# Eight experts as one run of equal steps, with six weight slots in the expert stage instead of four

**Profile.** The page is one execution under the profiler, slowest core; times in us unless marked ns, Lnnn a source line. Parts: engine busy times, 40 slices in busy tenths (PEclk is TensorE's granted clock), DMA queues, the critical chain, the costliest instruction groups (busy, mean ns, idle before and its releaser), DMA issues.

```text
span 2517.7 us, 33172 instructions
## 1 busy us (share of the span) xinstructions
PE 2298.4 (91%) x12052; PEld 1897.3 (75%) x12052; DVE 1688.4 (67%) x1929; ACT 1197.5 (48%) x1213; POOL 130.5 (5%) x171
## 2 busy tenths in 40 slices
PE   6999999798997899999887799999899999999994
PEld 4988677577996898766676687878787777878782
DVE  6677465545545677555554787878687878788783
ACT  4443211423334444222252475667566666667671
POOL 1020100100001011010100000000000000000000
PEclk8999999898998899999997899999999999999997
DMA  7445322253555545323141598989899898989891
GB/s 253 155 156 178 103 87 79 84 167 118 169 182 165 162 154 181 115 91 122 59 151 50 214 359 305 350 315 343 288 353 328 328 328 310 338 321 360 310 346 71
DMA packets 276954, 537.98 MB, mean 214 GB/s; under 512 B 9421, under 2 KB 89357, under 8 KB 276805
## 3 DMA queue, kind: packets, MB, share of 16 engines
q1 hardware_dynamic: 273124, 526.23, 59.7%
q0 software_dynamic: 3680, 9.80, 1.3%
HBM read 532.32 MB, written 3.67 MB: 213 GB/s over the span
## 4 chain that ended last, share of the span: by engine, by line
PE 75%; issue 12%; DVE 5%; ACT 4%; DMA 3%; POOL 0%; DVEq 0%; ACTq 0%; SPq 0%; POOLq 0%
PE ps L971 34%; PE ps L974 17%; PE ps L1030 6%; PE ps L1141 4%; PE ps L1129 3%; ACT wsp L426 2%; PE ps L953 2%; DVE wsp L431 1%; PE ps L1335 1%; DMA ring<-in_w_ada 1%; PE ps L1155 1%; PE ps L1346 1%; PE ps L1015 1%; DVE dnx L1636 1%; DMA ring<-in_w_e_down 1%
## 5 line engine op out<-in xcount | busy, mean ns | idle before, releaser
L431 DVE TENSOR_TENSOR wsp<-ring,wsp 128x2048 fp32r<-128x2048 f32 x469 | 1062.6, 2288 | 245.8 <-ACT wsp L426 240.9
L426 ACT ACTIVATE wsp<-ring 128x2048 fp32r<-128x2048 f32 x469 | 891.4, 1915 | 363.5 <-PE ps L974 225.0
L971 PE MATMUL ps<-wsp,hT 128*128 128x512 f32 (+1 forms) x3456 | 797.4, 380 | 64.1 <-ACT wsp L426 48.4
L971 PEld LDWEIGHTS ps<-wsp,hT 128*128 128x128 f32 x3456 | 614.0, 193 | 187.8 <-issue 46.8
L974 PE MATMUL ps<-wsp,hT 128*128 128x512 f32 (+1 forms) x1728 | 410.5, 371 | 1.7 <-DVE wsp L431 1.4
L974 PEld LDWEIGHTS ps<-wsp,hT 128*128 128x128 f32 x1728 | 303.4, 190 | 62.2 <-DVE wsp L431 7.8
L971 PE MATMUL ps<-wsp,fT 128*128 128x512 f32 x1072 | 273.7, 401 | 22.2 <-ACT wsp L426 20.6
L971 PEld LDWEIGHTS ps<-wsp,fT 128*128 128x128 f32 x1072 | 206.2, 194 | 67.2 <-issue 22.3
L974 PE MATMUL ps<-wsp,fT 128*128 128x512 f32 x536 | 143.2, 393 | 0.4 <-DVE wsp L431 0.4
L1030 PE MATMUL ps<-hT,wsp 128*128 128x256 f32 x1152 | 142.2, 287 | 0.0
L1030 PEld LDWEIGHTS ps<-hT,wsp 128*128 128x128 f32 x1152 | 141.3, 195 | 0.0
(11 more groups left out here) (269 smaller groups left out, 1898.1 us busy)
## 6 DMA issues: line engine op xcount, KB each, us to landing
ring<-in_w_e_gate SPq DMA_DIRECT2D x112, 1024.0 KB, 7.2
ring<-in_w_e_up SPq DMA_DIRECT2D x112, 1024.0 KB, 7.0
ring<-in_w_e_down SPq DMA_DIRECT2D x112, 1024.0 KB, 6.6
ring<-in_w_in SPq DMA_DIRECT2D x60, 1024.0 KB, 5.4
ring<-in_w_ada SPq DMA_DIRECT2D x48, 1024.0 KB, 5.3
ring<-in_w_ff_gate SPq DMA_DIRECT2D x11, 1024.0 KB, 5.3
ring<-in_w_ff_up SPq DMA_DIRECT2D x11, 1024.0 KB, 5.4
ring<-in_w_ff_down SPq DMA_DIRECT2D x11, 1024.0 KB, 5.5
```

The source lines that it names most:

```text
L426: act.activation(part(u, 0), unit(u), ACT.Copy).then_inc(unit_hi, 1)
L431: dve.tensor_tensor(part(u, 1), unit(u), part(u, 0).bitcast(F32), ALU.subtract).then_inc(unit_lo, 1)
L971: mm(o, (hi, lo)[x], part(u, 0)[:, c:c + wide], start=(first and x == 0), stop=False)
```

**Starting point.**

- median of three runs: 2515.44 us
- the profiled execution: 2519.49 us, of which 2517.7 us lie between its first and last instruction (the span)
- PE busy over the span: 2298.4 us (91%)
- DVE, ACT busy: 1688.4 us (67%), 1197.5 us (48%)
- DMA: 537.98 MB, mean 214 GB/s
- expert stage, first to last weight product: about 1404 to 2476 us of the span

**Task.**

```
logits = h @ w_router;  top_v, top_i = top_k(logits, 2);  wts = softmax(top_v)
combine = sum(one_hot(top_i, 8) * wts)
for e in range(8):                       # w_e_gate, w_e_up: 1024 x 3584;  w_e_down: 3584 x 1024
    out += combine[:, e] * (silu(h @ wg[e]) * (h @ wu[e])) @ wd[e]
```

**Patch.** The ring gets two more slots for the expert stage, cut from `qreg`, with six landing counts of their own. The eight experts become one run of steps: step 0 of every expert but the first also has the down product of the expert before (block 6), so that every step has gate and up of one block and down of the block before it, and only the last expert keeps an eighth step. The hooks of `back` and `fetch` stand one step later (`back` in steps 1 to 4, `fetch` in steps 3 to 6), and `ye` waits for the units that the merged step adds. On ACT the silu waits for the gate's two units alone and stands ahead of the second down unit's `high`; DVE's `mu` waits by itself until PE is done with the four units.

```diff
+MRING = 6
+        ready_moe = [sem("moe_ready%d" % j) for j in range(MRING)]
+        more_ring = cut(qreg, 0, (MRING - RING, UNIT))
         def unit(u):
-            return ring[:, u % RING, :]
+            if u < u_moe:
+                return ring[:, u % RING, :]
+            j = (u - u_moe) % MRING
+            return ring[:, (u_moe + j) % RING, :] if j < RING else more_ring[:, j - RING, :]
...
-        def gu(f):
-            return 6 * f - 2 if f else 0
+        def expert_steps(i, u, first, last):
+            i1 = i - 1 if isinstance(i, int) else i + (-1)
+            for f in range(FB + last):
+                head = first and f == 0
+                n = u if head else u + 6 * f - 2
+                prev = None if head else (f - 1, i) if f else (FB - 1, i1)
+                yield f, n, n + (4 if f < FB else 0), prev
...
                 def hook(f):
-                    if prev and f in (0, 1, 2, 3):
-                        back(i - 1 if isinstance(i, int) else i + (-1), 1 - j, f)
-                    if next_ and f in (2, 3, 4, 5):
-                        fetch(i + 1, i + 1, 1 - j, f)
-                body(i, j, u, r, hook)
+                    if prev and f in (1, 2, 3, 4):
+                        back(i - 1 if isinstance(i, int) else i + (-1), 1 - j, f - 1, 4)
+                    if next_ and f in (3, 4, 5, 6):
+                        fetch(i + 1, i + 1, 1 - j, f - 1)
+                body(i, j, u, r, hook, not prev, not next_)
...
             def load(u, src, dst=None, i=0, per=LOOP):
-                wait_lo(sp, u - RING, i, per)
+                if u < u_moe + MRING:
+                    wait_lo(sp, u - RING if u < u_moe + RING else u_moe - 1, i, per)
+                    if u == u_moe + RING:
+                        wait_used(sp, u_out[1] + 7)
+                else:
+                    wait_lo(sp, u - MRING, i, per)
...
@@ -916,26 +940,26 @@
-                                high(act, n, r)
-                                high(act, n + 1, r)
+                                high(act, nd, r)
                             if f < FB:
-                                wait_used(act, u + gu(f) + 3, r)
+                                wait_used(act, n + 1, r)
                                 act.wait_ge(moe_v.sem, moe_v.at("mu%d" % (f - 1), 0, i) if f else moe_v.at("mu%d" % (FB - 1), 0, i - 1))
                                 omo.inc(AC(f_hs[0], ps[:, 0, :], ACT.Silu), "si%d" % f)
                                 hook(f)
+                            if prev:
+                                high(act, nd + 1, r)
...
@@ -1346,34 +1370,33 @@
-                            if f:
-                                pe.wait_ge(moe_v.sem, moe_v.at("hl%d" % (f - 1), 0, i))
+                            if prev:
+                                pe.wait_ge(moe_v.sem, moe_v.at("hl%d" % fp, 0, ip))
+                                if fp == 0:
+                                    pe.wait_ge(post_v.sem, post_v.at("ye", 0, i - 1))
...
@@ -1880,9 +1903,9 @@
-                            dve.wait_ge(unit_used, i * U_EXP + (sp_(u_moe) + U_EXP + WRING))
+                            dve.wait_ge(unit_used, i * U_EXP + (sp_(u_moe) + U_EXP + WRING + more))
...
-                                    if f == 0 and x == 1:
-                                        hook(0)
+                                    if f == 1 and x == 1:
+                                        hook(1)
...
                                 dve.wait_ge(moe_a.sem, moe_a.at("si%d" % f, 0, i))
+                                wait_used(dve, n + 3, r)
                                 omo.inc(TT(f_hid[f % 2], f_hs[0], ps[:, 1, :], ALU.mult), "mu%d" % f)
-                                if f:
+                                if f > 1:
                                     hook(f)
```

More of the change, by code:

```diff
@@ L464, in experts @@
             for f in (0, 1, 2, 3):
-                back(NEXP - 1, 1, f)
+                back(NEXP - 1, 1, f, 0)
             def second(e, x):
@@ L559, in _, with expert @@
                 else:
-                    def expert(e, u, i=0):
+                    def expert(e, e1, u, i=0, first=False, last=False):
                         we = [A[n][0, bass.ds(e, 1)].rearrange("e (k p) n -> (e k) p n", p=P)
                               for n in ("w_e_gate", "w_e_up")]
-                        wd = A["w_e_down"][0, bass.ds(e, 1)].rearrange("e (f k p) n -> (e f) p k n", p=P, k=2)
-                        for f in range(FB + 1):
+                        wd, wd1 = (None if x is None else A["w_e_down"][0, bass.ds(x, 1)].rearrange("e (f k p) n -> (e f) p k n", p=P, k=2)
+                                   for x in (e, e1))
+                        for f, n, nd, prev in expert_steps(0, u, first, last):
                             if f < FB:
@@ L917, in fetch, with body @@
                                     "ge%d" % h)
-                    def body(i, slot, u, r, hook):
-                        for f in range(FB + 1):
-                            n = u + gu(f)
+                    def body(i, slot, u, r, hook, first, last):
+                        for f, n, nd, prev in expert_steps(i, u, first, last):
                             if f < FB:
@@ L937, in body @@
                                 hook(f)
-                    experts(act, fetch, body, lambda i, slot, f: None)
+                            if prev:
+                                high(act, nd + 1, r)
+                    experts(act, fetch, body, lambda i, slot, f, more: None)
                 if l == 0:
@@ L1337, in fetch, with back @@
                             opr.inc(ins, "ga%d" % h)
-                    def back(i, slot, f):
+                    def back(i, slot, f, more):
                         g = f - 1
```

74 lines of the change are left out of this document (38 added, 36 removed).

**Estimate beforehand.** PE bounds the expert stage, with its loss at the ends of experts. Terms 66.0 + 3.0 + 1.4 = 70.4 us off the profiled 2519.49 gave 2449.1, less 4.05 above the median: 2445 us, range 2437 to 2470.

**Effect.** Change in run time: -2.6%.

The changed kernel takes 2449.4 us (median of 4 runs, 2448.14 to 2450.65) against 2515.03 us (4 runs, 2512.82 to 2516.43): ratio 0.974, 95% interval 0.9723 to 0.9757. That is 65.6 us less. 2445 us was forecast, with a range of 2437 to 2470. The profiled execution took 2450.65 us, 68.8 us less than the one before, where the sum said 70.4.

What follows compares the result with a forecast made beforehand.

Steps and rivals of the forecast that it cites:

- Merged steps: At seven expert borders, down units cover both conversion chains; the period falls from 134.55 to 125.12 us, saving 66.0 us.
- 2 x 2.58 of gap, the rest clock: At each expert border, the 9.43 us cost was two PE gaps of 2.58 us plus lower granted clock.
- Head: Expert 0's first step, without down units: PE's loss falls from 4.2 to about 1.2 us, gaining 3.0 us.
- Six slots: Weight ring in the expert stage: deeper supply removes the last expert's lag, gaining 1.4 us, within 3 us either way.
- The silu's wait: ACT's shorter wait and DVE's own wait for up: worth 0 to 0.6 us a step, hidden under down units, taken as 0.
- `ye`: DVE's `ye`, one step later, ends before the third unit's `high`: cost taken as 0, uncovered 8 us in all.
- The waits on SP: Fifth load waits for PE's eighth unit of the projection ahead: could cost or spare 4.9 us, taken as 0.
- rival C: DMA engines with five loads under way instead of three: costlier units make the kernel slower, 2546 us; chance 0.03.
- it lay 4.05 us above the median: Final sum: profiled 2519.49 less 70.4 gives 2449.1 us; its 4.05 us excess is then removed, giving 2445 us.
- A: Expert stage: weight supply becomes the bound at 342 GB/s, an expert taking 128.8 us, time 2472 us; chance 0.09.
- B: Expert borders: DVE reaches `mu` or `gl` after PE, leaving half the border gain, 2479 us; chance 0.07.
- D: Expert borders: the gap only moves into another step, so the change does nothing, time stays at 2515 us; chance 0.02.

Runs made afterwards that it cites:

- second profile: The kernel before, run unchanged once more for another profile: 2515.86 us, ratio 1.0005, its expert stage 1068.3 us.
- late silu: Changed kernel with ACT's silu put back behind both down units' `high` and waiting for all four units: 2453.57 us, ratio 0.9753.
- slots alone: Kernel before with six slots in the expert stage and steps not merged: 2517.7 us, ratio 1.0005.
- filled gaps: Kernel before with 20 unread matmuls put into each of the two PE gaps at every border between experts: 2510.75 us, ratio 0.9975.
- six slots and light products: Changed kernel, six slots, without the products of the tokens' low part with the weights' high part: 2345.93 us.
- The light kernel with four: Changed kernel with four slots, without the products of the tokens' low part with the weights' high part: 2420.5 us.

**Why the prediction was right.**

**Merged steps, 66.0 us.** Right in place and size. By the table the seven experts take 66.5 us less (63.7 against the second profile); that stretch also holds the 1.4 of the six slots, so 67.4 were due in it. The period was taken from plain steps and came to 125.12; it is 124.95, and 126.2 where the loop turns. Changed one at a time, four slots and the late silu keep this gain, and the slots alone don't bring it, so the merged order is the cause. The hooks' move by one step is part of that order and was not run apart. The working had one wrong line, "2 x 2.58 of gap, the rest clock", and one that holds for 11 gaps of 14 only, "Each gap has a second price". The rest, 4.3 us, is about half clock (2.1, or 1.7 by the second profile) and half `low` units that come late behind the gaps and the turn of the loop. The sum didn't rest on that split, since it was made of periods, and so the error cost nothing; it would have, for a change that only kept the clock up, as the filled gaps show.

**Head, 3.0 us.** 109.6 - 106.6 = 3.0 us. The wait that is left is the one named, `mu`. The kernel with the late silu loses 2.8 of it again.

**Six slots, 1.4 us in the last expert.** With four slots the last expert takes 1.3 us longer. That the term is small follows from the argument: PE's pace, 2.98 us a unit, is just slower than a quarter of a slot's round, 2.95. Its size agrees by luck. It was read from one lag in the last expert of one profile, and the second profile of the same kernel has no such lag.

**Terms of nothing.** The silu's wait: the seven experts agree within 0.2 us with and without it. `ye` (L1910 now): DVE waits in it for PE once, 1.9 us, after the last expert. The waits on SP: ACT waits for no landing in the stage. The 4.9 us of the earlier trace rows, which that term and rival C take as a load alone, are of a load beside which the next was issued 2.3 us later. Spare on DVE: 2.1 us, found by using it up. The tail, which was to keep its gap, keeps it; it is 2.3 us shorter than in the first profile before and 1.1 than in the second, and the slots alone, without merged steps, have 20.3 as well, so this is scatter of the tail and no gain of the change.

**Where the number was off.** 2445 us was 4.4 too low. The weak step is the last one, "it lay 4.05 us above the median": it takes 70.4 us off the median although they were read in an execution 4.05 us above it. The changed kernel's profiled execution lies only 1.25 us above its median. If a part of the 70.4 was excess of that one execution, it was taken off twice. The second profile speaks for this, with 3.8 us less in the stage and two falls of the clock fewer. The six slots alone speak against it: their profiled execution lies 5.8 us above its median and has 1069.5 us in the stage. The time outside the stage (the profiled execution's less the stage) scatters as well, in code that none of the kernels touches: 1447.4 us before, 1450.4 after, 1447.9 to 1454.0 in the other profiles of the table. So where the 4.4 us come from stays open.

**Rivals.** A (weights the bound) needs a supply slower than PE: it comes true at three slots and not at four. B (another wait at the border) needs 2.1 us more on DVE. C (more loads in flight cost more than they overlap) doesn't appear: with six slots and light products the rate rises to 394 GB/s. D fell with the result.

**What to carry to other kernels.**

Price a stall by the period with and without it, not by its gap times a clock: behind a gap other operands can be late too, and then a part of the low clock hides there. If one place in a repeated pattern has nothing to lie over its chain of conversions, bring the neighbour's work there and count the chain's spare on every engine; here the smallest was 2.1 us, on VectorE. A deeper buffer pays by its round divided by its slots, and only where that is longer than the consumer's pace.

**What was not expected of the hardware.**

A turn of the hardware loop costs PE time that the trace puts on `issue`, or on a `high` of ACT that isn't the one PE needs. The first profile before has 2.1 and 2.3 us, the changed kernel 0.95 and 0.94, and the periods with a turn took 2.9 and 1.3 us longer. It scatters: over the profiles of the table a turn has 2.1 to 3.7 us of idle PE in the old order, and from under 0.1 to 2.6 in the merged one.

The DMA records of the traces show what goes with it. At every turn in the table's profiles a packet of 16 KB on the queue for instructions (q8) comes just ahead of PE's restart, and PE starts again 1.4 to 2.1 us after it has ended: in the changed kernel the packet ends at 1772.73 and PE starts at 1774.68, and in the longest case of the merged order, 2.6 us with four slots, the packet ends at 2024.35 and PE starts at 2026.05. The light kernel with six slots has no such packet at either turn, and PE is idle for 0.2 us there. The light kernel with four has none at one turn (0.2 us), and at the other two packets and 7.3 us. The Trainium skill ("Runtime: NRT & Kernel Launch", section "Instruction fetch mechanics") says that a taken branch outside the fetched pages forces a fetch. The packets agree with that; that they are the cause rests on their timing alone.

The more loads a ring allowed in flight, the longer one 1 MiB unit took to land, medians in 1560:2260: 5.1 us with three slots, 6.8 with four, 7.7 with six while PE set the pace, 11.1 with six when the light products let the loads run.
